# Taking each core's own token rows out of the shared token load instead of loading them again

## The diff under test

The tokens of each core are rotated on the host, so that its own 64 come last and the 16 halo tokens right before them; the array with all tokens now differs by core. `x_win`, its DMA and its chain of operations are gone. `win_t` is computed by DVE from the last 80 columns of each block of `x_t`, times the gain and times `root_rows`. The residual's rows are copied by ACT from `x_t` into `x_own` (64 columns of each block) and turned by eight products with the identity. The masks of attention become a window of seen positions in the rotated order; tokens before the sequence's start, which were zero rows, are masked in the convolution by a column `in_sequence`. `table` becomes narrower, by 66 columns.

```diff
 def late_columns(z):
-    return {"own_token": (0, z.T), "key_token": (z.T, z.TB), "mask_token": (z.T + z.TB, 1),
-            "head": (z.T + z.TB + 1, 1)}
+    return {"last_seen": (0, 1), "first_seen": (1, 1), "head": (2, 1), "in_sequence": (3, 1)}
+def first_token(z, core):
+    return (core + 1) * z.T % z.S
...
-            sp.dma_start(x_win[0:WIN, :], dram["x_win"]).then_inc(win_in, 16)
...
-            pool.wait_ge(win_squared, 1)
-            nc.gpsimd.tensor_scalar(st(VAR_WIN, 1, win_rows), st(SS_WIN, 1, win_rows), 1.0 / D, EPS, ALU.mult, ALU.add
-                                    ).then_inc(win_var, 1)
-            pool.wait_ge(win_var, 1)
-            nc.gpsimd.tensor_tensor(st(R_WIN, 1, win_rows), st(VAR_WIN, 1, win_rows), st(POWER, 1, win_rows), ALU.pow
-                                    ).then_inc(win_root, 1)
...
-                    pe.wait_ge(ident_ready, 1)
-                    pe.wait_ge(win_normed, 1)
-                    for j in range(DB):
-                        mm = nc.tensor.transpose(banks[WIN_BANK[j // 4]][:, j % 4 * WIN:(j % 4 + 1) * WIN],
-                                                 win_normed_x[0:WIN, j * P:(j + 1) * P], ident[0:WIN, 0:WIN])
...
-            pe.wait_ge(win_kept, 2)
+            pe.wait_ge(win_kept, DB)
             halves(QCB_BANK, "qcb", DB, AW, own_rows)
...
-                                      own[:, j * T:(j + 1) * T], start=j == 0, stop=j == TB - 1)
+                                      tri[:, S - T - j * P:S - j * P].bitcast(F32), start=j == 0, stop=j == TB - 1)
...
-            for a in range(2):
-                nc.tensor.matmul(banks[OUT_BANK][half_rows(a), :], ident[0:WIN, HALO:WIN],
-                                 x_win[0:WIN, a * HALF:(a + 1) * HALF], start=True, stop=False)
+            pe.wait_ge(own_taken, 1)
+            for j in range(DB // 2):
+                for a in range(2):
+                    k = a * (DB // 2) + j
+                    nc.tensor.matmul(banks[OUT_BANK][half_rows(a), j * P:(j + 1) * P], x_own[:, k * T:(k + 1) * T],
+                                     ident, start=j == 0, stop=False)
...
-            act.wait_ge(win_in, 16)
-            nc.scalar.activation(win_normed_x[0:WIN, :], x_win[0:WIN, :], ACT.Square, accum_out=st(SS_WIN, 1, slice(0, WIN))
-                                 ).then_inc(win_squared, 1)
...
-            act.wait_ge(win_kept, 2)
+            act.wait_ge(root_rows_done, 1)
+            nc.scalar.activation(root_rows[:], banks[ROOT_BANK][:], ACT.Copy).then_inc(root_rows_kept, 1)
+            nc.scalar.activation(x_own[:].rearrange("p (k t) -> p k t", t=T),
+                                 x_t[:].rearrange("p (k t) -> p k t", t=S)[:, :, S - T:S], ACT.Copy).then_inc(own_taken, 1)
+            act.wait_ge(own_taken, 1)
+            act.wait_ge(win_kept, DB)
             nc.scalar.activation(win_hi[:], win_t[:], ACT.Copy).then_inc(win_hi_ready, 1)
...
-            act.wait_ge(root_rows_done, 1)
-            nc.scalar.activation(root_rows[:], banks[ROOT_BANK][:], ACT.Copy).then_inc(root_rows_kept, 1)
...
-            nc.vector.tensor_scalar(win_normed_x[0:WIN, :], x_win[0:WIN, :], st(R_WIN, 1, slice(0, WIN)), None, ALU.mult
-                                    ).then_inc(win_normed, 1)
...
-            for b in range(2):
-                dve.wait_ge(win_turned, b + 1)
-                times_vec(win_t[:, 4 * b * WIN:4 * (b + 1) * WIN], WIN_BANK[b], V_ATTN + 4 * b, 4, WIN, win_kept)
+            dve.wait_ge(root_rows_kept, 1)
+            for k in range(DB):
+                nc.vector.scalar_tensor_tensor(
+                    out=win_t[:, k * WIN:(k + 1) * WIN], in0=x_t[:, (k + 1) * S - WIN:(k + 1) * S],
+                    scalar=vecs[:, V_ATTN + k:V_ATTN + k + 1], in1=root_rows[:, S - WIN:S], op0=ALU.mult, op1=ALU.mult
+                    ).then_inc(win_kept, 1)
...
-            nc.vector.tensor_scalar(aug_keys[T:P, :], aug_parts[T:P, :], const(late, LATE, "mask_token")[T:P, :], NEG_INF,
-                                    ALU.is_gt, ALU.mult).then_inc(masks_ready, 1)
+            nc.vector.tensor_scalar(aug_keys[T:P, :], aug_parts[T:P, :], const(late, LATE, "first_seen")[T:P, :], None,
+                                    ALU.is_lt).then_inc(masks_ready, 1)
+            dve.wait_ge(masks_ready, 2)
+            nc.vector.scalar_tensor_tensor(
+                out=aug_keys[T:P, :], in0=aug_parts[T:P, :], scalar=const(late, LATE, "last_seen")[T:P, :],
+                in1=aug_keys[T:P, :].bitcast(F32), op0=ALU.is_gt, op1=ALU.max).then_inc(masks_ready, 1)
...
-            for j in range(TB):
-                nc.vector.tensor_scalar(own[:, j * T:(j + 1) * T], const(late, LATE, "own_token"),
-                                        const(late, LATE, "key_token")[:, j:j + 1], None, ALU.is_ge).then_inc(masks_ready, 1)
...
-            nc.vector.tensor_tensor(zed[0:WIN, :], banks[CC_BANK][0:WIN, :], cv[0:WIN, :], ALU.mult).then_inc(z_ready, 1)
+            nc.vector.scalar_tensor_tensor(out=zed[0:WIN, :], in0=banks[CC_BANK][0:WIN, :],
+                                           scalar=const(late, LATE, "in_sequence")[0:WIN, :], in1=cv[0:WIN, :],
+                                           op0=ALU.mult, op1=ALU.mult).then_inc(z_ready, 1)
...
+    placed = np.roll(x, -first_token(z, core), 0)
```

More of the change, by code:

```diff
@@ L181, in hybrid_rows @@
         w_f = keep("w_f", DB * QUAD)
-        x_win = keep("x_win", D)
-        at = region(D)
-        win_normed_x, branch_t = place("win_normed_x", at, D), place("branch_t", at, 3 * WB * T)
+        x_own, branch_t = keep("x_own", DB * T), keep("branch_t", 3 * WB * T)
         win_t, q_diag = keep("win_t", DB * WIN), keep("q_diag", WB * P)
@@ L239, in hybrid_rows @@
         banks = [ctx.enter_context(nc.psum_tensor(f"bank{b}", [P, 512], F32)) for b in range(8)]
-        SS_WIN, VAR_WIN, R_WIN, VAR_X, R_X = 0, 1, 2, 4, 8
+        VAR_X, R_X = 4, 8
         MAX, NMAX, SUM, RECIP = 16, 20, 24, 28
@@ L254, in hybrid_rows @@
         pool_m = const(early, EARLY, "pool")
-        sel, own, rest = const(early, EARLY, "sel"), keep("own", TB * T), const(early, EARLY, "rest")
+        sel, rest = const(early, EARLY, "sel"), const(early, EARLY, "rest")
         LOGIT, ABS, LN, LOG_F = 0, TB * H, 2 * TB * H, 3 * TB * H
@@ L288, in hybrid_rows @@
         slot_used = sem("slot_used")
-        win_in, table_in, x_first_in, x_rest_in = sem("win_in"), sem("table_in"), sem("x_first_in"), sem("x_rest_in")
+        table_in, x_first_in, x_rest_in = sem("table_in"), sem("x_first_in"), sem("x_rest_in")
         x_in = [x_first_in, x_first_in] + [sem("x_second_in")] * 2 + [x_rest_in] * (DB - 4)
@@ L329, in hybrid_rows @@
         x2_root, x3_root, x2_kept = sem("x2_root"), sem("x3_root"), sem("x2_kept")
-        win_turned, win_kept = sem("win_turned"), sem("win_kept")
+        own_taken, win_kept = sem("own_taken"), sem("win_kept")
         win_hi_ready, win_lo_ready = sem("win_hi_ready"), sem("win_lo_ready")
@@ L444, in _ @@
             pool.wait_ge(roots, 1)
-            nc.gpsimd.tensor_copy(aug_rows[T:P, :].rearrange("p (n t) -> p n t", t=T),
-                                  ident[T:P, T:P].unsqueeze(1).to_broadcast([T, 2 * WB, T])).then_inc(tables, 1)
+            nc.gpsimd.tensor_scalar(aug_rows[T:P, :].rearrange("p (n t) -> p n t", t=T),
+                                    ident[T:P, T:P].unsqueeze(1).to_broadcast([T, 2 * WB, T]), NEG_INF, None, ALU.mult
+                                    ).then_inc(tables, 1)
             pool.wait_ge(tables, 3)
@@ L557, in _ @@
             mm.then_inc(q_turned, 1)
-            pe.wait_ge(masks_ready, 3 + TB)
+            pe.wait_ge(masks_ready, 4)
             pe.wait_ge(log_f, 4)
@@ L918, in _ @@
             split_weights("v", 5, DB)
-            dve.wait_ge(win_in, 16)
-            dve.wait_ge(win_root, 1)
-            nc.vector.tensor_scalar(win_normed_x[0:WIN, :], x_win[0:WIN, :], st(R_WIN, 1, slice(0, WIN)), None, ALU.mult
-                                    ).then_inc(win_normed, 1)
             dve.wait_ge(x_summed, 1)
@@ L1135, in core_constants @@
         early[first + z.H:first + 2 * z.H, rest_at] = 1.0
-    row = np.arange(P)
     late = np.zeros((P, sum(n for _, n in late_columns(z).values())), np.float32)
-    late[:, 0:z.T] = tok[None, :]
-    late[:, z.T:z.T + z.TB] = row[:, None] + P * np.arange(z.TB)[None, :]
-    late[z.T:, late_columns(z)["mask_token"][0]] = tok
+    late[z.T:, late_columns(z)["last_seen"][0]] = z.S - z.T + np.arange(z.T)
+    late[z.T:, late_columns(z)["first_seen"][0]] = z.S - z.T - t0
+    late[0:z.WIN, late_columns(z)["in_sequence"][0]] = win >= 0
     for first in (0, QUAD):
@@ L1195, in weight_layout, with token_layout @@
                           + [vec(a["conv_w"][0][n]) for n in range(z.TAPS)], 1)
-    x_t = a["x"][0].T.reshape(z.DB, P, z.S).transpose(1, 0, 2).reshape(P, -1)
-    out["x_first"] = np.ascontiguousarray(np.concatenate([vecs, x_t[:, 0:2 * z.S]], 1))
```

(20 more changed lines are left out.)

6 lines of the change are left out of this document (removed).

## What the kernel has to compute

```
h = rms_norm(x);  proj = h @ w_in -> q, k, v, f_logit, u, cv, cb, cc, g
y_a = attention(q, k, v) with logit bias F[t] - F[s], F = cumsum(log_sigmoid(f_logit + b)), causal
y_b = trailing means of u over 2, 4, 8, 16 tokens, minus the token, mapped and scaled
y_c = cb * causal_conv3(cc * cv)
mixed = sum over the branches of sigmoid(gate) * (y @ w_proj)
x = x + mixed @ w_out;   h = rms_norm(x)
x = x + (silu(a) * b) @ w_down;   out = rms_norm(x)
```

## The kernel as it stood

| | us |
|---|---|
| time, median of 2 runs | 242.48 (242.08 to 242.88) |
| the profiled execution's own time | 242.69 |
| its span on the slowest core (core 0) | 240.1 |
| span of core 4, which the page shows | 239.9 |
| span of the quickest core (core 7) | 236.4 |

### Its profile

One profiled execution on the slowest core, in us unless ns is written; L12 is line 12 of the kernel. 1 busy time (PEld: TensorE's weight loads), 2 busy tenths in 40 slices (PEclk: granted clock), 3 DMA queues, 4 the chain that ended last, 5 costly groups with the idle time before them and its releaser, 6 DMA issues.

```text
span 239.9 us, 2415 instructions; the slowest of 8 cores (236.4 to 240.1 us)
## 1 busy us (share of the span) xinstructions
PE 197.2 (82%) x969; PEld 98.9 (41%) x969; DVE 65.6 (27%) x126; ACT 63.4 (26%) x106; POOL 21.7 (9%) x33
## 2 busy tenths in 40 slices
PE   0399799999999999999999889986667666557691
PEld 0277488355466888534453224321112122112120
DVE  0553254588189420408304311010001001000002
ACT  3465523967289220025150001300100000000001
POOL 7108970000000000000000000000000000000000
PEclk9999999999999999999999999999999999999998
DMA  5999999999999999999999999999999999999941
GB/s 149 256 307 351 339 336 313 361 324 328 354 332 335 336 346 303 339 346 333 329 331 327 354 325 344 336 346 337 335 334 313 340 340 341 321 347 339 282 173 44
DMA packets 11642, 75.69 MB, mean 316 GB/s; under 512 B 1304, under 2 KB 1432, under 8 KB 3824
## 3 DMA queue, kind: packets, MB, share of 16 engines
q1 hardware_dynamic: 11632, 75.55, 95.0%
HBM read 75.28 MB, written 0.26 MB: 315 GB/s over the span
## 4 chain that ended last, share of the span: by engine, by line
PE 47%; issue 38%; DMA 5%; POOL 4%; DVE 2%; ACT 1%; SPq 1%; POOLq 0%; DVEq 0%; ACTq 0%
PE bank L468 19%; PE bank L478 7%; DMA x_all<-in_x_rest 5%; POOL squares_sum L429 3%; PE bank L483 3%; PE bank L482 3%; PE bank L480 3%; PE bank L481 3%; PE bank L632 2%; ACT x_hi L755 1%; PE bank L651 1%; PE bank L663 1%; PE bank L675 1%; PE bank L586 1%; PE bank L579 0%
## 5 line engine op out<-in xcount | busy, mean ns | idle before, releaser
L468 PE MATMUL bank<-ring,h_t 128*64 128x512 f32 (+1 forms) x160 | 33.6, 557 | 9.2 <-DMA ring<-in_b 5.9
L468 PE MATMUL bank<-ring,win_t 128*64 128x512 f32 x128 | 28.4, 595 | 0.0
L478 PE MATMUL bank<-w_hi,x_hi 128*128 128x512 f32 x32 | 14.2, 443 | 11.2 <-DVE w_lo L903 11.2
L468 PEld LDWEIGHTS bank<-ring,h_t 128*64 128x64 f32 x160 | 10.4, 136 | 30.9 <-issue 14.4
L901 DVE TENSOR_TENSOR w_lo<-ring,w_hi 128x512 fp32r<-128x512 f32 x24 | 16.0, 691 | 8.5 <-ACT w_hi L770 8.4
L731 PE MATMUL bank<-ring,hidden_t 128*64 128x512 f32 x52 | 12.9, 604 | 6.3 <-DMA ring<-in_down 6.1
L903 DVE SCALAR_TENSOR_TENSOR w_lo<-ring,x_all,w_hi 128x512 fp32r<-128x512 f32 x16 | 11.8, 753 | 19.8 <-ACT w_hi L770 19.7
L1103 DVE SCALAR_TENSOR_TENSOR hidden<-bank,stat,silu 128x512 f32<-128x512 f32 (+1 forms) x3 | 2.1, 707 | 54.0 <-PE bank L468 54.0
L468 PEld LDWEIGHTS bank<-ring,win_t 128*64 128x64 f32 x128 | 8.8, 137 | 17.1 <-issue 17.1
L770 ACT ACTIVATE w_hi<-ring 128x512 fp32r<-128x512 f32 x24 | 14.5, 634 | 2.3 <-PE bank L483 1.5
L770 ACT ACTIVATE w_hi<-ring,x_all 128x512 fp32r<-128x512 f32 x16 | 11.3, 718 | 11.4 <-PE bank L481 7.6
(11 more groups left out here) (178 smaller groups left out, 244.4 us busy)
## 6 DMA issues: line engine op xcount, KB each, us to landing
ring<-in_gate SPq DMA_DIRECT2D x12, 1024.0 KB, 28.2
ring<-in_a SPq DMA_DIRECT2D x6, 1024.0 KB, 29.9
ring<-in_b SPq DMA_DIRECT2D x6, 1024.0 KB, 31.1
ring<-in_down SPq DMA_DIRECT2D x5, 1024.0 KB, 31.6
ring<-in_qcb SPq DMA_DIRECT2D x4, 1024.0 KB, 22.9
ring<-in_cvcc SPq DMA_DIRECT2D x4, 1024.0 KB, 24.4
ring<-in_proj SPq DMA_DIRECT2D x4, 1024.0 KB, 29.1
ring<-in_a SPq DMA_DIRECT2D x4, 768.0 KB, 30.9
```

The lines of the kernel that those rows point to most:

```text
L468: mm = nc.tensor.matmul(banks[bank][half_rows(a), 0:width], lhs(k), slot_cols(what, k // 2, (k % 2 * 2 + a) * width, width), start=k == 0 ...
L478: nc.tensor.matmul(out, r_hi, c_hi, start=k == 0, stop=False)
```

## Measured

The edit saved 0.88% of the run time.

The changed kernel takes 240.75 us (median of 22 runs, 239.64 to 242.52) against 242.88 for the kernel before (21 runs on the same chip): ratio 0.9912, 95% interval 0.989 to 0.9934, or 2.13 us less (1.6 to 2.7). That is faster, by less than 2%. The forecast of 241.4 had the direction and lies 0.65 us above the measured time; the gain that it worked out, 1.08 us, is half of the measured one.

The account below looks back on a forecast made before the run. The kernel was taken as bound by its DMA queue's bytes, PE close behind on the slower die. Profiled 242.69 us less 1.08 gave 241.6; with the runs' median 0.2 lower, 241.4 us was forecast, range 240.1 to 242.9.

Parts of the forecast that it names:

- The bound: Whole kernel: bound by the bytes on its DMA queue, with PE close behind on the slower die.
- The DMA term: Queue ahead of every weight: 0.361 MB less at 335 GB/s, 1.08 us gained; bounds nothing to 1.46 us.
- SyncE's saved issue: SyncE's DMA issues: one of 0.50 us saved, counted as nothing; gain 1.96 us if it shifted everything.
- The window's chain: Early, `root_diag` to q and cb: `win_t` ready at 40.3 us, hidden with 0.9 us to spare.
- PE's saving: Early window chain: PE loses eight turns and is some 0.34 us earlier.
- v's copies: ACT, behind `win_hi`: start at 41.0 against 40.82 before, 0.2 us later; costed at nothing.
- the logits: DVE, behind `win_lo`: may start a few tenths after 41.62 us, under cover; costed at nothing.
- The residual: PE, late: two products of 512 columns become eight of 128, 0.3 us more (nothing to 1.2); nothing at the end.
- The masks: Attention on DVE: four `own` products go, one pass of at most 0.75 us comes, under the products of u; nothing.
- Nothing gained: Rival, chance 0.14: PE on the slower die sets the end, its work not shorter; 242.5 us.
- A fixed price per DMA: Rival, chance 0.08: each queued DMA costs 1.4 us fixed besides bytes, so gain 2.5 us; 240.0 us.
- Slower: Rival, chance 0.06: `win_t`'s new chain holds up q and cb on PE, and the residual adds; 244.6 us.

Follow-up runs that it names:

- load put back: Changed kernel plus a DMA of 80 x 1024 floats behind the table, read by nobody: 237.85 us, 1.0002 (second chip); 238.27 us, 0.9972 (third).
- tiny load: Changed kernel plus one DMA of 80 x 8 floats (2.5 KB) at the removed load's old place: 238.19 us, ratio 0.9954 to the kernel before.
- late load: Changed kernel plus a DMA of 80 x 1024 floats among the weights, behind the last item of `gate1`: 237.85 us, ratio 0.9983 to the kernel before.
- five loads: Changed kernel plus five DMAs of 80 x 1024 floats, at the old place and behind `cvcc`, `proj1`, `a0`, `a2`: 243.09 us, ratio 1.0177 to before.
- old chain without the load: Kernel before without `x_win`'s DMA, tile filled with ones by GpSimd: 236.96 us, 0.9941 (second chip); 236.99 us, 0.9944 (fourth).
- light kernel before: Kernel before without the two correction products of each split pair on PE: 237.88 us, ratio 0.9984 to the kernel before.
- light changed kernel: Changed kernel without the two correction products of each split pair on PE: 236.36 us, ratio 0.9919 to the kernel before.

## Looking back

### Why the prediction was right, and where not

**The bound: right.** The kernel is held by its DMA queue. On the second chip the load put back restores the time (1.0002); the load taken away from the old kernel gives the gain (0.9941, 0.9944); and taking two thirds of the split products from PE gives nothing (0.9984). Where PE ran at the low clock on the third chip, PE was the bound as much as the queue, and the step holds only in part.

**The DMA term: mis-sized.** This is the step that failed. It set 0.361 MB at the rate of the middle of the run, 335 GB/s, and got 1.08 us. Measured where PE waits for weights: 1.36 in the mean span (standard error 0.10) and 1.45 us in the time; for the load put back at the head, 1.45 where 0.97 was due. The upper bound of the same step, 0.361 MB at the 248 GB/s of the first 20 us, was 1.46; the runs lie at that end. The prediction had the row for it in the earlier trace rows and took the other one. The rate of the place does not explain all, though: the load among the weights, where the rate is 339 GB/s, cost 1.20, and the last four of five 1.12 each (standard error 0.05), 0.15 to 0.2 more than their bytes. That excess goes with bytes, as the tiny load has none of it.

The trace of the late load has a candidate that the prediction did not look at, the packets' own durations. The load's 80 packets of 4 KB are the only ones of that size between 60 and 100 us, and they took 246 ns each on the mean over the eight cores; the 8 KB packets of the weights in the same stretch took 384. Per byte that is 1.28 times as long. 80 packets of 246 ns over 16 engines are 1.23 us, an estimate beside the 1.20 measured. The four later ones of the five loads (257 ns) make 1.28, beside 1.12 in the mean span and 1.27 on the third chip's cores at the high clock. The load at the head by the same count (278 to 290 ns, from the 464 packets of 4 KB in the first 20 us less the 384 of the kernels without it) makes 1.39 to 1.45, beside 1.45. But the 128 packets of 2.5 KB took 135 ns, which makes 1.08, and that load cost as much as the 80 rows (0.05 less, standard error 0.13). So the packets are a likely cause of the excess, and not a shown one.

**The result on the first chip, 2.13 us, is larger again.** Of it 1.05 lie in the mean span, measured against one execution of the kernel before, and up to 0.8 outside the spans. On the other chips, too, the time outside the largest span was 2.04 to 2.16 us on the mean for the kernel before and 1.78 to 1.83 for the changed kernel and its variants, so 0.2 to 0.4 us of the gain shows in no instruction. The changed kernel with the load put back has 1.80, and the old chain without the load 2.15 and 1.92, so it is not the load; the light kernel before has 1.79, so it is not the old chain alone. Its cause stays open, and with it up to 0.8 of the 1.05 us that the prediction was short on this chip.

**SyncE's saved issue: right at nothing.** An issue more in the tiny-load kernel cost nothing measurable.

**The window's chain: hidden, as forecast; PE's saving mis-sized.** Eight products in 1.79 us (forecast 1.95), `win_t` 1.04 us ahead of its use (forecast 0.9), no wait at q and cb. The forecast start of 41.2 us for them was missed, 40.40, but by the 1.02 us of this core's earlier tokens; taken from `root_diag` on, it was 0.25 late: of the 0.34 us that PE was to win by the turns it loses, 0.1 came (6.40 to 6.30 us). v's copies moved by 40.10 + 1.02 - 40.82 = 0.3 us (forecast 0.2), and the logits started without a wait.

**The residual: mis-sized, harmless.** 0.3 us more was forecast; it is 1.0 us as before. The eight products, sixteen matmuls in the trace, stream as many columns as the two did, and their busy time is the same.

**The masks: right at nothing.** One pass of 751 ns under other work.

**The rivals.** *Nothing gained* was not the outcome on the first chip, where the cores of the changed kernel end alike at either clock (237.61 us on the mean at 0.86 to 0.88, 237.59 at 0.98 to 1.00). But its mechanism is real: on the third chip, with 339 to 341 GB/s instead of 335, PE at a clock of 0.81 in the long stretch takes over half of the gain, by waiting for no weight. The prediction argued against it from core 2's earlier end; what decides is whether PE's waits for weights are longer than the gain. *A fixed price per DMA* is refuted: 1.4 us was its price, and the tiny load cost nothing (0.16 us less in the mean span, standard error 0.16; 0.13 less on the cores at the high clock, standard error 0.30), the five loads 0.97 each, bytes and all. The rule that the prediction quoted from the Trainium skill (page "DMA: Bandwidth & Descriptors", section "Anatomy of one DMA", for DMAs issued from GpSimd: about 2.0 us fixed, plus the bytes at 436 GB/s), added up, would by estimate have made the five loads 5 x 2.75 = 13.8 us. These, issued from SyncE into a queue with a DMA share of 1.00, cost 4.86, so it can't be added up here. *Slower* did not occur; no wait was put in the removed one's place.

### What to carry to other kernels

In a kernel whose DMA share is 1.00, a load that can be taken from data already on the chip is worth its bytes at the steady rate and somewhat more, even if nobody waited for it, as long as the next engine in line still waits for data; a fixed price per DMA did not show. Price it at the steady rate, at the rate of the place it stands in and by the durations of its packets, and then look at the waits of the next engine: the gain ends where that engine no longer waits for data. The mean span over all cores shows differences that the slowest core's time hides in its scatter.

### What the runs showed of the hardware

Less work on PE went with a lower granted clock. On the fourth chip the changed kernel ran at 0.99 to 1.00 on all cores, and the light one, with fewer products, at 0.82 to 0.84. Core 0 of the light one was at 1.00 in the first 20 us, with PE busy for 6.6 us of them, and at 0.79 from 20 to 60 us, busy for 31.3 of 40; the full kernel was busy for 10.3 and 37.7 us there and stayed at 1.00. Cores of the light changed kernel, and its row of core 0 at 60 to 100 us:

```profile
core 0: 235.9 us, clock 0.826
...
core 7: 233.0 us, clock 0.831
```

```profile
60.00:100.00 40.00, 38.54 (x127) 18.77 (x123) 19.88 (x34) 17.67 (x31) 0.00 (x0) 0.77 0.99 337
```

PE is busy for 38.5 of 40 us there all the same, with 127 matmuls where the full kernel had 182: the matmuls of `x_hi` by `w_hi`, which lie between 77 and 98 us in the full kernel, took 489 ns on the mean, against 389 there. This cost the light kernel no time that shows (mean span 233.60 against 233.78): its weights arrive at 337 GB/s in this stretch, the full kernel's at 335. Why the clock fell was not tried.

The same kernel before took 242.9 us on the first chip and 238.4 to 239.0 on the three others, with 335 to 336 GB/s through the middle on the first chip against 338 to 341 in the kernels traced on the others: 75.7 MB at 335 and at 339 to 341 differ by 2.7 to 4.0 us, most of it. By this estimate a chip's DMA rate moves this kernel more than the change does.
